# Weight-chunk splits on GpSimd issued in quarters, and GpSimd's two waits on the differential attention taken out

## The chip, the cores and the metric

One core of one Trainium2 chip runs the whole program. The metric is the device time of one execution in microseconds, as the median of several runs.

## The reference

Two transformer blocks over 512 tokens of width 1024, in float32. The part of the second block that the change touches, cut short:

```python
proj = jnp.dot(h, w_in[l])                      # [512, 1024] @ [1024, 8192]
rq, rk, rv, rg, dq, dk, dv, gate_r, gate_d = jnp.split(proj, IN_OFFSETS, axis=-1)
ret_out = jnp.dot(ro * jax.nn.silu(rg), w_ret_o[l])
# differential attention: 4 heads, two score maps each, 4 query blocks of 128
s = jnp.einsum('bqhcd,bkhcd->bhcqk', q, k) * scale          # causal
p = jax.nn.softmax(s, axis=-1)
a = p[:, :, 0] - lam * p[:, :, 1]
o = jnp.einsum('bhqk,bkhe->bqhe', a, v)
diff_out = jnp.dot(head_rms(o) * diff_norm * (1 - lambda_init), w_diff_o[l])
merged = jax.nn.sigmoid(gate_r) * ret_out + jax.nn.sigmoid(gate_d) * diff_out
x = x + g1 * jnp.dot(merged, w_out[l])
```

After it come a hierarchical mixture of experts and a last norm.

## The kernel before

Every large product is made of three fp32r matmuls (`three`, lines 264 to 266): each float32 operand is taken apart into a high part and the rest, and high by high, high by low and low by high are added in PSUM. A weight matrix is cut into chunks of 128 x 2048 floats (1 MB). SyncE loads a chunk into one of three `raw` buffers; a chunk's split writes the high part to `whi` (a copy that rounds to fp32r) and the rest to `wlo` (raw minus high), both double buffered; TensorE then runs 48 matmuls of 512 columns on it. A unit is the two chunks of 512 output columns.

GpSimd makes most of the splits (`split_chunk`): it waits until the chunk has landed, and until TensorE has used chunk n - 2, whose buffers it overwrites (`used[n - PAIR]`); it runs one `tensor_scalar` (L241) and, after a wait on the semaphore of its own copy, one `tensor_tensor` (L243). `stream_split(pool, upto)` issues the splits up to chunk `upto + 1`. In two stages ScalarE and VectorE make the splits instead.

The differential attention runs in two halves, of two heads each. For each half TensorE makes the queries, keys and values of the half (three units), then runs `attention(half)`: eight units of work j = 0 to 7, a head and a query block each. A unit j goes through this chain:

- TensorE: the scores (L1993), issued two units ahead.
- VectorE, one unit ahead (`maxima`): the causal mask added in PSUM (L2179), the row maximum from PSUM (L2182), and its negative (L2184, 128x2).
- ScalarE: two exponentials into `dif_p` (L2105).
- VectorE: the reciprocals of the sums (L2193, 128x2), the second times lambda (L2195, 128x1), the first map scaled (L2196), the second added to it (L2199). Their semaphore `dif` counts four steps a unit; the last is named "a".
- TensorE: the transposes of `dif_p` (L2005); ScalarE copies them to `dif_t` (L2116). After units 3 and 7 TensorE multiplies by the values (L2020), after which ScalarE reads the result out.

In VectorE's queue the order is: maxima of j + 1, then the four steps of j. Between its attention work TensorE has pieces of the product for the gate (`gate_piece`): they use two further chunks of the half, g0 and g1, whose splits GpSimd makes before the half's work is done. The piece (3, 0) in unit 4 is the last to use g0, and the piece (3, 1) in unit 5 is the last to use g1. After unit 7 and its values TensorE goes on to the next linear units, whose first two chunks are called c0 and c1 here (they are chunks g1 + 1 and g1 + 2): in the first half the next half's queries, in the second half `w_diff_o_2`.

GpSimd's program of this stage is

```python
for half in range(2):
    stream_split(pool, U_dif[half][1])
    pool.wait_ge(*dif.at("a", 8 * half + 7))
stream_split(pool, out_end)
```

so after g1 it waits until VectorE has made "a" of unit 7 of the half, and splits c0 and c1 only then. After the second half the merge follows: VectorE multiplies and adds (L2244, L2246) and writes the low parts for the last product (L2251), for which TensorE waits tile by tile.

Of the kernel before, what the change touches and what calls it, by code (L numbers as in the profile page):

```python
# [14 lines left out]
F32 = mybir.dt.float32  # L15
F32R = mybir.dt.float32r
I32 = mybir.dt.int32
ALU = mybir.AluOpType
# [109 lines left out]
def build(nc, IN, out):  # L128
    ctx = ExitStack()
    with ctx:  # L130
        names = {}

        def sem(name):
            return ctx.enter_context(nc.semaphore(name))
# [10 lines left out]
        def late(name):  # L145

            late_sems.append(late_ctx.enter_context(nc.semaphore(name)))
            return late_sems[-1]
# [6 lines left out]
        def place(name, at, shape, dtype=F32):  # L155
            n = int(np.prod(shape[1:]))
            assert at + n <= slab_floats, (name, at + n)
            names[name] = nc.alloc_sbuf_tensor_at(name, shape, dtype, offset=base + 4 * at)
            return names[name]
# [10 lines left out]
        raw = place("raw", o_raw, [P, RAW, CHUNK])  # L170
        whi = place("whi", o_whi, [P, PAIR, CHUNK], F32R)
        wlo = place("wlo", o_wlo, [P, PAIR, CHUNK], F32R)
# [24 lines left out]
        split_hi, split_done, chunk_used = sem("split_hi"), sem("split_done"), sem("chunk_used")  # L197
# [37 lines left out]
        def split_chunk(pool, n):  # L235
            _, rows, cols = chunks[n]
            w, r, s = rows * cols, n % RAW, n % PAIR
            pool.wait_ge(raw_full[r], 16 * (n // RAW + 1))
            if n >= PAIR:
                pool.wait_ge(*used[n - PAIR])  # L240
            nc.gpsimd.tensor_scalar(whi[:, s, 0:w], raw[:, r, 0:w], 1.0, 1.0, ALU.mult, ALU.mult).then_inc(split_hi, 1)  # L241
            pool.wait_ge(split_hi, n + 1)
            nc.gpsimd.tensor_tensor(wlo[:, s, 0:w], raw[:, r, 0:w], whi[:, s, 0:w].bitcast(F32),  # L243
                                    ALU.subtract).then_inc(split_done, 1)

        def chunk_high(act, n):

            _, rows, cols = chunks[n]
            w, r, s = rows * cols, n % RAW, n % PAIR
            act.wait_ge(raw_full[r], 16 * (n // RAW + 1))  # L250
            if n >= PAIR:
                act.wait_ge(*used[n - PAIR])
            nc.scalar.activation(whi[:, s, 0:w], raw[:, r, 0:w], ACT.Copy).then_inc(split_hi, 1)  # L253

        def chunk_low(dve, n):

            _, rows, cols = chunks[n]
            w, r, s = rows * cols, n % RAW, n % PAIR
            dve.wait_ge(split_hi, n + 1)
            nc.vector.tensor_tensor(wlo[:, s, 0:w], raw[:, r, 0:w], whi[:, s, 0:w].bitcast(F32), ALU.subtract).then_inc(split_done, 1)  # L260
# [108 lines left out]
        U_dif, U_gd, gd_chunks = [], [], []  # L369
# [33 lines left out]
        def stream_split(pool, upto_chunk):  # L403
            while done_split[0] < min(upto_chunk + PAIR, len(chunks)):
                split_chunk(pool, done_split[0])
                done_split[0] += 1
# [1473 lines left out]
        dif = Steps(late("dif_dve"), "inv", "lam", "a0", "a")  # L1880
# [53 lines left out]
        with phase() as block:  # L1934
# [18 lines left out]

            @block.gpsimd
            def _(pool):
                for half in range(2):
                    stream_split(pool, U_dif[half][1])
                    pool.wait_ge(*dif.at("a", 8 * half + 7))
                stream_split(pool, out_end)

            @block.tensor
# [981 lines left out]
```

## Time and profile before

| what | value |
| --- | --- |
| median of 3 runs | 2050.13 us (2045.96 to 2051.37) |
| the profiled execution | 2049.68 us, span 2047.8 us |
| TensorE matmuls, busy | 1946.3 us, 95% of the span |
| VectorE busy | 1348.2 us, 66% |
| ScalarE busy | 926.1 us, 45% |
| GpSimd busy | 511.9 us, 25% |
| mean granted TensorE clock | 0.976 |

The span is the time between the first and the last instruction of the profiled execution. A busy time is the time in which the engine had an instruction under way. An idle time comes with the instruction that ended it, the releaser. The granted clock is TensorE's, with 1.00 for 2.4 GHz and 0.50 for 1.2 GHz.

### The profile page before, as it was taken

The page shows a single profiled execution, that of the slowest core. Times are in us where ns is not written, and L with a number is a line of the kernel's source. Part 1 is how long each engine was busy: PE and PEld are TensorE (multiplying, and loading weights), DVE is VectorE, ACT ScalarE, POOL GpSimd, SP SyncE. Part 2 cuts the span into 40 slices and gives each one's busy share as a digit, 9 for nine tenths or more (in the row PEclk, how much of TensorE's full clock was granted, in tenths as well). Part 3 has the DMA queues.
Part 4 walks back from the last instruction along what each step waited for, and adds up shares of the span by engine and source line. Part 5 has one row for each costly group of instructions (what it writes and reads, how often), then busy time and mean ns, then how long its engine had stood idle before and what let it go on. Part 6 is the DMA issues. An engine that isn't in the chain of part 4 may idle for free. (4 is left out here: it accounts for less than half of the span.)

```text
span 2047.8 us, 24088 instructions
## 1 busy us (share of the span) xinstructions
PE 1946.3 (95%) x8922; PEld 1576.4 (77%) x8922; DVE 1348.2 (66%) x1423; ACT 926.1 (45%) x1005; POOL 511.9 (25%) x266
## 2 busy tenths in 40 slices
PE   7998889999999999999999999999999999999993
PEld 5876787888888878768887776887877888787882
DVE  5439756666664568342054563747988998999994
ACT  2235335322323451231003213235877887878873
POOL 3520013000000005526562543600122222222222
PEclk9999999999999989999999999989999999999996
DMA  5311102655653322343325261332999999999994
GB/s 172 110 62 62 35 21 86 209 178 197 204 175 120 107 90 71 102 146 103 103 86 223 83 247 44 125 134 85 370 361 372 358 367 365 383 374 377 369 360 154
DMA packets 115163, 388.51 MB, mean 190 GB/s; under 512 B 21333, under 2 KB 23668, under 8 KB 88334
## 3 DMA queue, kind: packets, MB, share of 16 engines
q1 hardware_dynamic: 98656, 353.00, 47.8%
q10 hardware_dynamic: 10382, 25.42, 3.9%
q0 software_dynamic: 6048, 9.03, 1.3%
q8 instruction: 52, 0.85, 0.2%
q14 instruction: 25, 0.20, 0.0%
HBM read 355.06 MB, written 45.35 MB: 196 GB/s over the span
## 5 line engine op out<-in xcount | busy, mean ns | idle before, releaser
L2859 DVE TENSOR_TENSOR m_lo<-m_raw,m_hi 128x2048 fp32r<-128x2048 f32 x200 | 449.3, 2286 | 12.1 <-ACT m_hi L2787 11.8
L2787 ACT ACTIVATE m_hi<-m_raw 128x2048 fp32r<-128x2048 f32 x200 | 383.3, 1920 | 105.4 <-DMA m_raw<-in_w_exp_gate_dram 62.7
L264 PE MATMUL ps<-xhi,whi 128*128 128x512 f32 x936 | 375.6, 401 | 11.9 <-DVE xlo L457 6.7
L266 PE MATMUL ps<-xhi,wlo 128*128 128x512 f32 x936 | 366.8, 392 | 0.0
L265 PE MATMUL ps<-xlo,whi 128*128 128x512 f32 x936 | 366.8, 392 | 0.0
L241 POOL TENSOR_SCALAR whi<-raw 128x2048 fp32r<-128x2048 f32 (+1 forms) x55 | 104.3, 1897 | 867.0 <-PE ps L266 728.9
L243 POOL TENSOR_TENSOR wlo<-raw,whi 128x2048 fp32r<-128x2048 f32 (+1 forms) x55 | 254.2, 4622 | 4.6
L264 PE MATMUL ps<-m_hi,xt_hi 128*128 128x512 f32 x544 | 218.7, 402 | 7.4 <-DVE xt_lo L2864 6.2
L264 PEld LDWEIGHTS ps<-xhi,whi 128*128 128x128 f32 x936 | 177.1, 189 | 56.1 <-issue 14.2
L265 PE MATMUL ps<-m_lo,xt_hi 128*128 128x512 f32 x544 | 215.8, 397 | 0.0
L266 PE MATMUL ps<-m_hi,xt_lo 128*128 128x512 f32 x544 | 214.3, 394 | 0.0
L265 PEld LDWEIGHTS ps<-xlo,whi 128*128 128x128 f32 x936 | 177.2, 189 | 38.8 <-issue 2.9
L266 PEld LDWEIGHTS ps<-xhi,wlo 128*128 128x128 f32 x936 | 177.0, 189 | 37.2
L264 PE MATMUL ps<-yhi,whi 128*128 128x512 f32 x448 | 176.0, 393 | 0.0
L266 PE MATMUL ps<-yhi,wlo 128*128 128x512 f32 x448 | 174.6, 390 | 0.0
L265 PE MATMUL ps<-ylo,whi 128*128 128x512 f32 x448 | 174.5, 390 | 0.0
L260 DVE TENSOR_TENSOR wlo<-raw,whi 128x2048 fp32r<-128x2048 f32 (+1 forms) x43 | 96.3, 2240 | 114.8 <-ACT whi L253 114.6
L253 ACT ACTIVATE whi<-raw 128x2048 fp32r<-128x2048 f32 (+1 forms) x41 | 76.7, 1870 | 178.5 <-PE ps L266 126.6
L264 PEld LDWEIGHTS ps<-m_hi,xt_hi 128*128 128x128 f32 x544 | 102.0, 188 | 33.5 <-issue 10.2
L266 PEld LDWEIGHTS ps<-m_hi,xt_lo 128*128 128x128 f32 x544 | 102.8, 189 | 24.1
L265 PEld LDWEIGHTS ps<-m_lo,xt_hi 128*128 128x128 f32 x544 | 102.6, 189 | 22.4
L2708 POOL TENSOR_TENSOR p_col<-p_col 128x1 f32<-128x1 f32 x34 | 42.3, 1243 | 273.8 <-ACT y_out L2806 273.8
(470 smaller groups left out, 3108.5 us busy)
## 6 DMA issues: line engine op xcount, KB each, us to landing
m_raw<-in_w_exp_gate_dram SPq DMA_DIRECT2D x68, 1024.0 KB, 6.1
m_raw<-in_w_exp_up_dram SPq DMA_DIRECT2D x68, 1024.0 KB, 6.5
m_raw<-in_w_exp_down_dram SPq DMA_DIRECT2D x68, 1024.0 KB, 6.5
raw<-in_w_in_dram SPq DMA_DIRECT2D x42, 1024.0 KB, 5.3
ada_w<-in_w_ada_dram ACTq DMA_DIRECT2D x48, 512.0 KB, 4.1
y_rows<-xhi SPq DMA_DIRECT2D x39, 512.0 KB, 10.2
raw<-in_w_up_dram SPq DMA_DIRECT2D x16, 1024.0 KB, 5.7
raw<-in_w_down_dram SPq DMA_DIRECT2D x16, 1024.0 KB, 5.2
```

What stands on the lines that cost most here:

```text
L241: nc.gpsimd.tensor_scalar(whi[:, s, 0:w], raw[:, r, 0:w], 1.0, 1.0, ALU.mult, ALU.mult).then_inc(split_hi, 1)
L243: nc.gpsimd.tensor_tensor(wlo[:, s, 0:w], raw[:, r, 0:w], whi[:, s, 0:w].bitcast(F32), ALU.subtract).then_inc(split_done, 1)
L253: nc.scalar.activation(whi[:, s, 0:w], raw[:, r, 0:w], ACT.Copy).then_inc(split_hi, 1)
L260: nc.vector.tensor_tensor(wlo[:, s, 0:w], raw[:, r, 0:w], whi[:, s, 0:w].bitcast(F32), ALU.subtract).then_inc(split_done, 1)
L264: nc.tensor.matmul(o, lh, rh, start=start, stop=False)
L265: nc.tensor.matmul(o, lh, rl, start=False, stop=False)
L266: return nc.tensor.matmul(o, ll, rh, start=False, stop=stop)
L2708: nc.gpsimd.tensor_tensor(p_col[:, 2:3], p_col[:, 0:1], p_col[:, 1:2], ALU.add)
L2787: nc.scalar.activation(m_hi[s][:], m_raw[s][:], ACT.Copy).then_inc(m_split, 1)
L2859: nc.vector.tensor_tensor(m_lo[s][:], m_raw[s][:], m_hi[s][:].bitcast(F32), ALU.subtract).then_inc(m_low, 1)
```

## The change

Each of a split's two instructions becomes four, over a quarter of the chunk's columns each (512 columns for a full chunk). Only the fourth signals, so the semaphores count as before: the four copies run, then the wait on the copy's semaphore, then the four subtractions. This holds for all splits that `split_chunk` makes, in both blocks. The copies of the very first two chunks (L846) and the splits on ScalarE and VectorE stay whole.

In the stage of the differential attention GpSimd's two waits on "a" of the last unit are gone. Its splits are issued in one go, and each waits only for its own chunk to land and for chunk n - 2 to be used.

```diff
--- before.py
+++ after.py
@@ -238,10 +238,14 @@
             pool.wait_ge(raw_full[r], 16 * (n // RAW + 1))
             if n >= PAIR:
                 pool.wait_ge(*used[n - PAIR])
-            nc.gpsimd.tensor_scalar(whi[:, s, 0:w], raw[:, r, 0:w], 1.0, 1.0, ALU.mult, ALU.mult).then_inc(split_hi, 1)
+            quarters = [slice(q * w // 4, (q + 1) * w // 4) for q in range(4)]
+            for q in quarters:
+                ins = nc.gpsimd.tensor_scalar(whi[:, s, q], raw[:, r, q], 1.0, 1.0, ALU.mult, ALU.mult)
+            ins.then_inc(split_hi, 1)
             pool.wait_ge(split_hi, n + 1)
-            nc.gpsimd.tensor_tensor(wlo[:, s, 0:w], raw[:, r, 0:w], whi[:, s, 0:w].bitcast(F32),
-                                    ALU.subtract).then_inc(split_done, 1)
+            for q in quarters:
+                ins = nc.gpsimd.tensor_tensor(wlo[:, s, q], raw[:, r, q], whi[:, s, q].bitcast(F32), ALU.subtract)
+            ins.then_inc(split_done, 1)
 
         def chunk_high(act, n):
 
@@ -1953,9 +1957,6 @@
 
             @block.gpsimd
             def _(pool):
-                for half in range(2):
-                    stream_split(pool, U_dif[half][1])
-                    pool.wait_ge(*dif.at("a", 8 * half + 7))
                 stream_split(pool, out_end)
 
             @block.tensor
```

## Rows read from the trace of the kernel before

**Rows 1.** The page: TensorE busy, share of the span, instructions.

```profile
PE 1946.3 (95%) x8922; PEld 1576.4 (77%) x8922; DVE 1348.2 (66%) x1423; ACT 926.1 (45%) x1005; POOL 511.9 (25%) x266
```

**Rows 2.** Waits of TensorE, whole span: us in total, times, longest.

```profile
PE ps L2005 <- DVE dif_p L2199: 5.6, 2, 2.8
...
PE ps L264 <- DVE xlo L2251: 0.9, 1, 0.9
```

**Rows 3.** GpSimd groups by form: busy us, mean ns | idle before.

```profile
L243 POOL TENSOR_TENSOR wlo<-raw,whi 128x2048 fp32r<-128x2048 f32 x53 | 249.4, 4706 | 4.4
L241 POOL TENSOR_SCALAR whi<-raw 128x2048 fp32r<-128x2048 f32 x53 | 102.2, 1929 | 855.4 <-PE ps L266 717.3 <-DVE dif_p L2199 72.5 <-PE ps L1122 65.6
...
L243 POOL TENSOR_TENSOR wlo<-raw,whi 128x1024 fp32r<-128x1024 f32 x2 | 4.8, 2396 | 0.2
L241 POOL TENSOR_SCALAR whi<-raw 128x1024 fp32r<-128x1024 f32 x2 | 2.1, 1046 | 11.6 <-PE ps L266 11.6
```

**Rows 4.** Timeline of GpSimd: start us, us, instruction [idle before, releaser].

```profile
1088.19 1.90 POOL L241 TENSOR_SCALAR whi<-raw 128x2048 fp32r<-128x2048 f32 x1 [4.28 <-PE ps L266]
1090.17 4.60 POOL L243 TENSOR_TENSOR wlo<-raw,whi 128x2048 fp32r<-128x2048 f32 x1
1131.02 1.90 POOL L241 TENSOR_SCALAR whi<-raw 128x2048 fp32r<-128x2048 f32 x1 [36.25 <-DVE dif_p L2199]
...
1152.00 1.91 POOL L241 TENSOR_SCALAR whi<-raw 128x2048 fp32r<-128x2048 f32 x1 [7.97 <-PE ps L266]
1153.99 4.92 POOL L243 TENSOR_TENSOR wlo<-raw,whi 128x2048 fp32r<-128x2048 f32 x1
```

**Rows 5.** Timeline of VectorE, first attention half, its start.

```profile
1091.20 3.60 DVE L2184 TENSOR_SCALAR dif_v<-dif_v 128x2 f32<-128x2 f32 x1
...
1095.29 0.35 DVE L2199 SCALAR_TENSOR_TENSOR dif_p<-dif_p,dif_v 128x128 f32<-128x128 f32 x1
```

**Rows 6.** Timeline of VectorE, after the first half.

```profile
1152.63 1.81 DVE L1899 TENSOR_TENSOR ylo<-dif_q,yhi 128x512 fp32r<-128x512 f32 x1 [0.70 <-ACT yhi L1911]
1154.37 5.10 DVE L1896 SCALAR_TENSOR_TENSOR dif_q<-dif_o,small,fq 128x512 f32<-128x512 f32 x1
```

**Rows 7.** Timeline of TensorE, first attention half.

```profile
1095.95 0.27 PE L2005 MATMUL ps<-cbase,dif_p 128*128 128x128 f32 x1
...
1109.20 4.58 PE L2020 MATMUL ps<-dif_t,fv 128*128 128x512 f32 x16 [0.69 <-ACT dif_t L2116]
...
1121.90 0.39 PE L266 MATMUL ps<-xhi,wlo 128*128 128x512 f32 x1
...
1127.67 0.52 PE L2005 MATMUL ps<-cbase,dif_p 128*128 128x128 f32 x3 [0.56 <-ACT dif_t L2116]
1130.99 1.11 PE L2005 MATMUL ps<-cbase,dif_p 128*128 128x128 f32 x4 [2.79 <-DVE dif_p L2199]
1132.79 6.35 PE L2020 MATMUL ps<-dif_t,fv 128*128 128x512 f32 x16 [0.69 <-ACT dif_t L2116]
1138.89 0.48 PE L264 MATMUL ps<-xhi,whi 128*128 128x512 f32 x1
```

**Rows 8.** Timeline of VectorE, last units of the first half.

```profile
1125.89 0.17 DVE L2184 TENSOR_SCALAR dif_v<-dif_v 128x2 f32<-128x2 f32 x1
...
1126.68 0.62 DVE L2199 SCALAR_TENSOR_TENSOR dif_p<-dif_p,dif_v 128x384 f32<-128x384 f32 x1
...
1129.59 0.16 DVE L2195 TENSOR_TENSOR dif_v<-dif_v,small 128x1 f32<-128x1 f32 x1
1129.66 0.48 DVE L2196 TENSOR_SCALAR dif_p<-dif_p,dif_v 128x512 f32<-128x512 f32 x1
1130.18 0.75 DVE L2199 SCALAR_TENSOR_TENSOR dif_p<-dif_p,dif_v 128x512 f32<-128x512 f32 x1
```

**Rows 9.** Busy time by engine in a stretch, granted clock, DMA share.

```profile
1132.00:1134.00 2.00, 1.31 (x3) 0.70 (x3) 0.00 (x0) 0.60 (x1) 1.92 (x2) 0.50 0.00 0
```

**Rows 10.** Timeline of VectorE, during the merge.

```profile
1305.80 5.09 DVE L2251 TENSOR_TENSOR xlo<-merged,xhi 128x512 fp32r<-128x512 f32 x1
```

## The prediction

> **What bounds the kernel now.** I read the page first. TensorE runs matmuls for 1946.3 of 2047.8 us [rows 1]: it is the bound, and another engine costs time only where TensorE stands still for it. So the second view is the list of TensorE's waits. Two of them belong to stages with GpSimd splits: in the attention halves TensorE waits for "a" of unit 7, 5.6 us in two waits, once a half, and in the merge it waits 0.9 us for the last low tile [rows 2]. The third view is GpSimd's groups by form and its timeline. In the linear stages a split starts as soon as TensorE frees a buffer, the copy takes 1.90 us and the subtraction 4.60, and GpSimd then idles 4.28 us until the next buffer comes free [rows 4]: a split is ready that long before TensorE wants it. The copy of the first chunk after a half starts at 1131.02, 0.1 us after "a" of unit 7, behind an idle time of 36.25 us [rows 4]; this is the wait that goes.
>
> The fourth view is the timeline of VectorE beside that of GpSimd, and the prediction hangs on it. The negative of a row maximum is 128x2 and takes 0.17 us when GpSimd is idle [rows 8]. The one that starts at 1091.20 takes 3.60 us and ends at 1094.80 [rows 5], just after GpSimd's subtraction, which ran from 1090.17 to 1094.77 [rows 4]. After the first half the same shows in larger instructions: L1899 takes 1.81 us and ends 0.5 us after the copy ends at 1153.91, and L1896, which is next in the queue at 1154.37, takes 5.10 us and ends 0.6 us after the subtraction ends at 1158.91 [rows 4, 6]. So VectorE instructions of these kinds wait for the end of the GpSimd instruction that is under way. And they take turns: when L1899 had gone through at the end of the copy, the subtraction (0.3 us longer than its undisturbed 4.60) went next, and L1896 waited for all of it.
>
> **What the change does to the splits.** The cost of an instruction that is not in its columns comes from the two sizes [rows 3, 4]: copy 1.046 us for 1024 columns against 1.90 for 2048, so 0.19 fixed; subtraction 2.396 against 4.60, so 0.19 fixed. A quarter of 512 columns then takes 0.62 us (copy) or 1.29 us (subtraction). A split goes from 6.50 to 7.64 us, +1.14; if instructions in a row overlap their fixed parts it is +0, with quarters of 0.48 and 1.15. In the linear stages this lies in the 4.28 us of idle time, of which 3.1 are left. If the cover were gone, each of 55 splits would cost what it is late.
>
> **The start of a half.** g1 is split from 1088.19 on. Now VectorE waits once, for the whole subtraction, and is then alone; "a" of unit 0 is there at 1095.64 [rows 5], and TensorE transposes at 1095.95 [rows 7]. With quarters the subtraction ends at 1095.9 and its four pieces meet the negative (1), the product with lambda, the scaling and the last addition one after the other: each gets through at the end of one quarter and the next has to wait for the next quarter. Laid out: quarters end at 1092.2, 1093.6, 1094.9 and 1096.5 with VectorE's shares between them, "a" comes at 1096.85, 1.2 us later. With quarters of 1.15 us it is 1095.6, no change. I take +0.6 per half, ends 0 and 1.2. So cutting the instruction does not shorten this chain: it has four members to be held up.
>
> **The end of a half.** This is where the moved splits go. Gate piece (3, 0) ends with the matmul that starts at 1121.90 [rows 7], so GpSimd may start c0 at about 1122.46 (the matmul's end at 1122.29 and, an estimate, 0.17 us more; the copy at 1131.02 came 0.09 us after its releaser) instead of 1131.02. Whole, c0 would run to 1129; in quarters its copies end at 1124.93 and its subtractions at 1126.30, 1127.6, 1129.0 and 1130.3 undisturbed. c1 follows at once (g1 is used up by 1127). Into this fall VectorE's steps for units 6 and 7 [rows 8]:
>
> - The negative (7), at 1125.89, waits for the end at 1126.30: ready at 1126.42, +0.5. ScalarE's exponentials (7) want it later than that, so nothing moves.
> - The lambda product (6) waits to 1127.69, the scaling (6) to 1129.07 (0.41 us long), the addition (6) to 1130.7. "a" of unit 6 is ready at 1131.3 and not at 1126.68 + 0.62 = 1127.30. TensorE's transposes (6), at 1127.67, have only 0.4 us in hand.
> - Behind them in VectorE's queue stands unit 7. Its lambda product (0.16), scaling (0.48) and addition (0.75) now meet the copy quarters of c1, which began when (6) was through: 1132.0, 1133.1, 1134.4. "a" of unit 7 comes at 1134.4 and not at 1130.18 + 0.75 = 1130.93: +3.5.
>
> The transposes (7) and the values stand behind this, and nothing else is in TensorE's queue. TensorE's 2.79 us wait [rows 7] grows by as much. With the shorter quarters the same layout gives +2.5. I take 3.0 per half. The lower bound is that of one wait for a subtraction quarter and no taking of turns, +1.3; the upper one is 3.5 for this mechanism.
>
> **The clock in the gap.** After its idle time TensorE runs the 16 value matmuls at a granted clock of 0.50 [rows 9], 1.2 GHz: they begin at 1132.79 and the next linear matmul at 1138.89, 6.10 us (the row's 6.35 less 0.25 of overlap), against 4.58 less the same overlap, 4.33, for the 16 after unit 3 [rows 7]. A longer gap can lengthen the slow stretch. At worst all 16 run at half speed, 8.7 us, +2.6; at best the stretch moves along, 0. I take +0.8 per half.
>
> **What the change gives.** That c0 and c1 are split sooner is worth nothing: c0, started at 1131.02, is ready at 1137.5 by its two durations, and TensorE wants it at 1138.89 [rows 4, 7]; c1 is wanted a whole chunk after that. SyncE's next loads, which wait for these splits, are issued up to 8 us sooner, into a stretch whose DMA share is 0.00 [rows 9]. In the merge L2251 stands 5.09 us at 1305.80 behind a whole subtraction [rows 10], and TensorE later waits 0.9 us [rows 2]. Quarters let the tiles through in smaller steps, but there two instructions a tile take turns with eight quarters, and the split that TensorE wants next comes up to 1 us later than its time. Ends -0.9 and +0.9; I take -0.4. In the other stages that have splits TensorE does not wait for VectorE today, so shorter holds are worth nothing.
>
> **Sum.** Two halves of 0.6 + 3.0 + 0.8 = 4.4 us make 8.8, less 0.4: +8.4 us. The profiled execution took 2049.68 us, 0.45 below the median of 2050.13. That gives 2058 us.
>
> The Trainium skill ("SBUF — State Buffer", Who interferes with whom) says the same of the pair of ports that the two engines share: an instruction with two SBUF inputs, or one in a two-port mode, holds it or waits for it as a whole. It adds that an instruction with at most one SBUF input outside these modes passes freely. By that rule the reciprocal does not wait; no row here shows one inside a GpSimd instruction. If it did wait, each unit's chain would have one more member, and the sum would be some 2 us higher. The page does not say who is next when both wait.
>
> **The rivals.**
>
> *Single waits.* VectorE, once through, keeps its turn for the rest of its chain, or the quarters of GpSimd leave room. Then the end of a half costs 1.3 us, its start 0.3, and the clock nothing: 3.2 - 0.4, about 2052.5. For it: only few places of the trace show a second wait right behind a first. Against it: L1896 is one, and its wait was a whole subtraction.
>
> *GpSimd keeps its turn between quarters.* Its next quarter is already queued when one ends, so VectorE waits for all four, as it did for the whole instruction. Then the negative (7) waits to 1130.3, the lambda product (6) for c1's copies to 1132.8, the scaling (6) for c1's subtractions to 1138, and "a" of unit 7 comes at about 1140.4: +9.5 per half, 2069 us. Against it: between two whole GpSimd instructions VectorE does get through [rows 4, 6], though there GpSimd waited for its own semaphore in between.
>
> *Faster.* The quarters free the chains behind which TensorE stands, and c0 doesn't disturb the end of the half. The price is the merge's 0.9 us and 0.3 per half at 1095.95, together -1.5, 2048.5. It decides if c0's split still starts after "a" of unit 7, for instance because its load is late; the point is 1131. Against it: c0's raw buffer came free with the split of the chunk before g0, so the load could be issued before 1088 and has 30 us.
>
> *Nothing changes:* GpSimd is held by another wait. The wait for TensorE's use of g0 does hold it, but only to 1122.4, as worked out.
>
> **How the numbers follow.** A change below 0.3% (6.1 us) can hardly be told from none. Forecast (turns are taken, +6 to +15) 0.48; single waits (+1 to +6) 0.29; GpSimd keeps its turn 0.12; faster or no effect 0.11, of which a half may come out beyond 0.3% for a reason not seen here. Slower by over 0.3%: 0.46 of the forecast and the 0.12, 0.58. Faster by over 0.3%: 0.05. Within: 0.37. The range starts below the faster rival, 2048, and its upper end takes the upper bounds of the forecast, 2 x (1.2 + 3.5 + 2.6) + 0.9 = 15.5, 2065, and a little towards the third case: 2068.
>
> **What would show it.** On the timeline of GpSimd, copy quarters of about 0.6 us and subtraction quarters of 1.2 to 1.3, and c0 starting 8 to 9 us sooner after each half's unit 5. In VectorE's timeline L2195, L2196 and L2199 of units 6 and 7 at 0.5 to 1.9 us each, and no L2184 of 3.60. In TensorE's waits L2005 behind L2199 at 10 to 13 us and not 5.6. The linear stages keep their period of 10.88 us. The prediction is wrong if TensorE's wait at the end of the halves stays below 3.5 us, if VectorE's instructions run through between quarters without turns, or if the linear stages' periods grow, which would mean that splits are late in every chunk.

## The result and the profile after

The changed kernel is slower: the ratio of its time to that of the kernel before is 1.0028, with a 95% interval of 1.0018 to 1.0038 (20 runs of each; medians 2054.74 and 2046.57 us). That is +5.7 us, 3.7 to 7.8. The two medians lie further apart, 8.2 us, and the ratio of the two means is 1.0034; so the size is known to 2 or 3 us only, and its sign is clear. The predicted +8.4 lies just above the interval; the changed kernel's median of 2054.7 us lies within the predicted range.

The page of the changed kernel, its top:

```profile
span 2052.0 us, 24418 instructions
...
PE 1953.0 (95%) x8922; PEld 1584.0 (77%) x8922; DVE 1289.3 (63%) x1423; ACT 927.0 (45%) x1005; POOL 580.1 (28%) x596
```

TensorE has as many matmuls as before, is busy 6.7 us longer with them, and is still the bound [rows 1]; GpSimd's time went from 512 to 580 us and its instructions from 266 to 596. TensorE's waits, whole span:

```profile
PE ps L2006 <- DVE dif_p L2200: 10.0, 4, 3.4
```

The wait for "a" is 10.0 us in four waits and was 5.6 in two; the wait for the last low tile of the merge is gone from the list [rows 2]. GpSimd's groups by form, and its timeline at the end of the first half:

```profile
L247 POOL TENSOR_TENSOR wlo<-raw,whi 128x512 fp32r<-128x512 f32 x212 | 284.7, 1374 | 4.4
L243 POOL TENSOR_SCALAR whi<-raw 128x512 fp32r<-128x512 f32 x212 | 140.1, 687 | 789.3 <-PE ps L270 723.7 <-PE ps L1126 65.6
```

```profile
1125.45 2.36 POOL L243 TENSOR_SCALAR whi<-raw 128x512 fp32r<-128x512 f32 x4 [26.80 <-PE ps L270]
1127.90 5.09 POOL L247 TENSOR_TENSOR wlo<-raw,whi 128x512 fp32r<-128x512 f32 x4
1132.96 3.26 POOL L243 TENSOR_SCALAR whi<-raw 128x512 fp32r<-128x512 f32 x4
1136.31 4.92 POOL L247 TENSOR_TENSOR wlo<-raw,whi 128x512 fp32r<-128x512 f32 x4
```

Four undisturbed copies take 2.36 us and four subtractions 5.03 to 5.09, a split 7.5 us (the median of 53); 7.64 was worked out. One quarter takes 0.62 and 1.29 us, as worked out, and begins 0.04 us before the one ahead of it ends. c0 starts 0.17 us after the end of the matmul that frees its buffer (1124.89 plus 0.39, below), and c1 right behind it, so both moved ahead of the end of the half. The linear stages keep their period of 10.88 us, and no split there or elsewhere takes longer than 10.2. The copies of c1 took 3.26 us and not 2.36: VectorE was in between. VectorE in the same stretch, from the negative (7) on:

```profile
1128.88 0.34 DVE L2185 TENSOR_SCALAR dif_v<-dif_v 128x2 f32<-128x2 f32 x1
1129.13 0.15 DVE L2194 RECIPROCAL dif_v<-dif_v 128x2 f32<-128x2 f32 x1
1129.32 1.13 DVE L2196 TENSOR_TENSOR dif_v<-dif_v,small 128x1 f32<-128x1 f32 x1
1130.37 1.50 DVE L2197 TENSOR_SCALAR dif_p<-dif_p,dif_v 128x384 f32<-128x384 f32 x1
1131.90 1.50 DVE L2200 SCALAR_TENSOR_TENSOR dif_p<-dif_p,dif_v 128x384 f32<-128x384 f32 x1
...
1133.51 0.37 DVE L2196 TENSOR_TENSOR dif_v<-dif_v,small 128x1 f32<-128x1 f32 x1
1133.81 0.93 DVE L2197 TENSOR_SCALAR dif_p<-dif_p,dif_v 128x512 f32<-128x512 f32 x1
1134.78 0.97 DVE L2200 SCALAR_TENSOR_TENSOR dif_p<-dif_p,dif_v 128x512 f32<-128x512 f32 x1
```

These answer to [rows 8], with this profile 2.99 us later at the end of unit 5. The reader is to see what each instruction takes against what it took before: the lambda product (6) 1.13 against 0.16, the scaling (6) 1.50 against 0.41, the addition (6) 1.50 against 0.62. Each waited for the end of a subtraction quarter, and each time the next quarter had gone in between. No negative of a row maximum takes longer than 0.88 us now; the longest were 3.60. Unit 7 then meets the shorter copies of c1: 0.37, 0.93, 0.97 against 0.16, 0.48, 0.75. The reciprocal at 1129.13 takes its 0.15 us, but it falls on the seam between two subtraction quarters (the first ends at 1129.19) and so shows little. A clear case is in the run with halves below: one of 0.15 us inside a subtraction that is under way. By the Trainium skill's rule ("SBUF — State Buffer", Who interferes with whom) an instruction with one SBUF input outside the two-port modes passes freely; that trace agrees, 0.15 us as undisturbed.

TensorE, the rows that answer to [rows 7]:

```profile
1124.89 0.39 PE L270 MATMUL ps<-xhi,wlo 128*128 128x512 f32 x1
...
1133.46 0.90 PE L2006 MATMUL ps<-cbase,dif_p 128*128 128x128 f32 x3 [3.36 <-DVE dif_p L2200]
1135.80 1.12 PE L2006 MATMUL ps<-cbase,dif_p 128*128 128x128 f32 x4 [1.44 <-DVE dif_p L2200]
1137.60 7.33 PE L2021 MATMUL ps<-dif_t,fv 128*128 128x512 f32 x16 [0.69 <-ACT dif_t L2117]
1144.68 0.48 PE L268 MATMUL ps<-xhi,whi 128*128 128x512 f32 x1
```

A stretch by itself. Its columns are the stretch, its length, the busy time and instructions of PE, PEld, DVE, ACT and POOL, the granted clock, the DMA share and GB/s:

```profile
1134.00:1138.00 4.00, 1.87 (x7) 1.11 (x6) 1.71 (x2) 1.09 (x2) 3.92 (x5) 0.50 0.83 262
```

Transposes (7) are 10.91 us behind the last matmul of piece (3, 0), and were 9.09. The values begin at a granted clock of 0.50, as before [rows 9], and take 7.08 us until the next linear matmul (6.10 before). The loads have moved too, into this stretch (DMA share 0.83, and 0.00 in [rows 9]); no experiment moves them alone.

How late TensorE is against its own trace of before, at the same instructions, in two profiles of the changed kernel (the second is from an experiment below):

| place | first | second |
| --- | --- | --- |
| end of unit 5, first half | 2.99 | 0.39 |
| transposes (7) | 4.81 | 2.20 |
| first linear matmul after it | 5.79 | 3.01 |
| transposes (7), second half | 7.62 | 4.81 |
| first linear matmul after it | 7.23 | 4.35 |
| the merge's last low tile | 6.14 | 3.26 |
| first router matmul (next stage) | 5.24 | 2.43 |
| after the 64 router matmuls | 8.34 | 5.52 |

The first line is not the change's. About 2 us of it arise between 307 and 322 us: the first profile has a wait of 2.2 us for a low tile where the second has 0.4, and right behind it a granted clock of 0.57 (320 to 324 us) where the second has 1.00. The second profile is 0.39 late at the end of unit 5. The steps that repeat are +1.82 at the end of each half, the values' clock (+0.98 and +0.81 in the first half, -0.39 and -0.46 in the second), -1.09 in the merge, -0.9 and -0.8 between the merge's last low tile and the first router matmul, and +3.1 in the router's matmuls. The last two were not in the prediction.

### The profile page after: what moved, and what is told of

Read it like the earlier page. It is cut to its first block and busy times, and to the rows that moved or that the text cites. A ratio compares the mean times of both kernels' runs of the same rounds, so it can differ in the third digit from the quotient of the medians.

```text
span 2052.0 us, 24418 instructions
## 1 busy us (share of the span) xinstructions
PE 1953.0 (95%) x8922; PEld 1584.0 (77%) x8922; DVE 1289.3 (63%) x1423; ACT 927.0 (45%) x1005; POOL 580.1 (28%) x596
## 5 line engine op out<-in xcount | busy, mean ns | idle before, releaser
L268 PE MATMUL ps<-xhi,whi 128*128 128x512 f32 x936 | 375.0, 401 | 10.2 <-DVE xlo L461 6.3
L243 POOL TENSOR_SCALAR whi<-raw 128x512 fp32r<-128x512 f32 (+1 forms) x220 | 143.2, 677 | 799.2 <-PE ps L270 733.5
L247 POOL TENSOR_TENSOR wlo<-raw,whi 128x512 fp32r<-128x512 f32 (+1 forms) x220 | 290.4, 1351 | 4.6
```

Of the source, the lines that this page charges most:

```text
L243: ins = nc.gpsimd.tensor_scalar(whi[:, s, q], raw[:, r, q], 1.0, 1.0, ALU.mult, ALU.mult)
L247: ins = nc.gpsimd.tensor_tensor(wlo[:, s, q], raw[:, r, q], whi[:, s, q].bitcast(F32), ALU.subtract)
L268: nc.tensor.matmul(o, lh, rh, start=start, stop=False)
```

## The experiments

Each was timed beside the kernel before, and a ratio is that of an experiment's time to it. An edit is to the changed kernel, where nothing else is said. "Waits for a" is TensorE's wait for VectorE's "a", in all.

**The two waits alone.** One part of the change, in the kernel before, splits left whole:

```diff
-for half in range(2):
-    stream_split(pool, U_dif[half][1])
-    pool.wait_ge(*dif.at("a", 8 * half + 7))
 stream_split(pool, out_end)
```

> Only GpSimd's two waits are taken out; every split stays one copy and one subtraction. Taking turns: the instructions of VectorE in units 6 and 7 now wait for whole subtractions of c0 and c1 (4.6 us each), the negative (7) for that of c0, the lambda product (6) for c1's copy, the scaling (6) for c1's subtraction. Laid out, 'a' of unit 7 comes about 7 us later than before in each half, and the kernel takes 14 to 18 us more than before, so more than the whole change. Rival, the quarters themselves are what costs (longer splits): no change against before. Rival, splitting sooner costs by moving the loads, whatever the size of an instruction: the same +6 us as the whole change.

Ratio 1.0049 (1.0031 to 1.0068). TensorE's waits, and VectorE at the end of the first half:

```profile
PE ps L2002 <- DVE dif_p L2196: 17.8, 2, 8.9
```

```profile
1127.81 3.13 DVE L2181 TENSOR_SCALAR dif_v<-dif_v 128x2 f32<-128x2 f32 x1
...
1131.04 1.74 DVE L2192 TENSOR_TENSOR dif_v<-dif_v,small 128x1 f32<-128x1 f32 x1
...
1133.15 4.73 DVE L2196 SCALAR_TENSOR_TENSOR dif_p<-dif_p,dif_v 128x384 f32<-128x384 f32 x1
```

17.8 us in place of 5.6. The negative (7) takes 3.13 us, up to the end of c0's subtraction, the lambda product 1.74, up to the end of c1's copy, and the addition (6) 4.73, the whole subtraction of c1. (Laid out was that the scaling (6) would meet it; that one got through before it.) In the trace TensorE is 15 us late at the merge. By the times it is +10 us, 6 to 14, less than the 14 to 18 expected; the whole change, timed with it, is +3.5, and the two intervals just touch (0.6 to 6.6). So the loss comes with the waits that were taken out, and the quarters make it smaller. That the quarters alone are what costs falls. That the size of a piece doesn't matter falls by the waits, 17.8 against 10.0 us.

**The quarters alone.** GpSimd's two waits are put back into the changed kernel:

```diff
+for half in range(2):
+    stream_split(pool, U_dif[half][1])
+    pool.wait_ge(*dif.at("a", 8 * half + 7))
 stream_split(pool, out_end)
```

> Splits in quarters, GpSimd's two waits kept. Taking turns: the end of a half is as before (TensorE waits 5.6 us there in all), the start of a half costs 0 to 0.2 us, and the merge's wait of 0.9 us is gone: -1 to 0 us. Rival, the quarters are what costs: +4 to +6 us, with a period of the linear stages over 10.88 us or waits of TensorE for GpSimd in the trace.

Ratio 0.9996 (0.9980 to 1.0012). Waits for "a" are 5.6 us in two waits, the merge's wait is gone, and TensorE is 1.13 us ahead of before behind the merge. It is 0.65 us behind after the router's matmuls: they take 13.51 us and not 10.42, by the granted clock of this stretch. First this kernel, then the kernel before, where the granted clock is 0.99 from 1358.2 to 1361.6 us and 0.50 behind it:

```profile
1356.00:1369.00 13.00, 13.00 (x64) 13.00 (x62) 3.94 (x7) 5.63 (x10) 0.95 (x1) 0.50 0.96 385
```

```profile
1358.00:1368.00 10.00, 10.00 (x64) 10.00 (x63) 3.21 (x6) 4.90 (x9) 0.95 (x1) 0.67 1.01 421
```

**The quarters alone, once more,** the same kernel:

> The kernel with quarters and the two waits kept, once more. Its first profile and those of the whole change have the 64 router matmuls at 13.5 us and not 10.4, all of it at a granted clock of 0.50. If that goes with the quarters, this profile has 13.5 us again and the kernel is +1 to +3 us over before; if it is chance of the execution, 10.4 us may as well come, and the kernel is within 2 us of before.

Ratio 1.0018 (1.0005 to 1.0030), and 13.51 us again. The two results of one kernel overlap between 1.0005 and 1.0012: the quarters by themselves cost about 0.1% or nothing. Both profiles of this kernel and both of the changed one have the long router stretch; those of eighths and of the moved piece with the whole change have it too (13.51, 13.52), the other eight of fourteen have 10.2 to 10.7, four of them with smaller pieces. So it comes back with a kernel and not by chance of the execution, as far as four profiles can show, but it does not go with quarters as such. Nor does it go simply with when TensorE gets there. Arriving 2.4 and 5.2 us later than before (the changed kernel) the stretch is long, arriving 3.6 us later (c1 held back, below) it is short.

**c1 held back,** c0 not; to the changed kernel this adds the waits one chunk later:

```diff
-stream_split(pool, out_end)
+for half in range(2):
+    stream_split(pool, U_dif[half][1] + 1)
+    pool.wait_ge(*dif.at("a", 8 * half + 7))
+stream_split(pool, out_end)
```

> The whole change, but GpSimd waits for 'a' of unit 7 between c0 and c1 and not before c0. Taking turns: unit 6 is as late as with the change, but unit 7 meets no split: its three instructions run undisturbed behind 'a' of unit 6, so 'a' of unit 7 comes 1.0 us later than before and not 1.8; with the clock +1 to +3.5 us over before. Rival, the quarters are what costs: +6 us as with the whole change. Rival, any split before the end of the half costs, by its share: half of the change, +3 us, with both units' instructions slower.

Ratio 1.0008 (0.9993 to 1.0023). VectorE, the three steps of unit 7:

```profile
1134.70 0.16 DVE L2199 TENSOR_TENSOR dif_v<-dif_v,small 128x1 f32<-128x1 f32 x1
1134.78 0.48 DVE L2200 TENSOR_SCALAR dif_p<-dif_p,dif_v 128x512 f32<-128x512 f32 x1
1135.29 0.75 DVE L2203 SCALAR_TENSOR_TENSOR dif_p<-dif_p,dif_v 128x512 f32<-128x512 f32 x1
```

```profile
PE ps L2009 <- DVE dif_p L2203: 7.4, 3, 3.4
```

They take 0.16, 0.48 and 0.75 us again, while those of unit 6 are as with the change (1.13, 1.50, 1.50). The transposes (7) come 1.05 us later than before and not 1.82; waits for "a" 7.4 us. Each split costs through the unit that it meets. The third theory, that half the splits would slow both units, falls. This is shown by the trace; the times (-1.4 to +4.7 us) do not tell this kernel from the one before nor from the changed one.

**The changed kernel again,** timed beside the waits alone, the first run of the quarters alone and c1 held back:

> The changed kernel once more, on the chip and in the rounds of the other three: +4 to +8 us over before, with TensorE's waits for 'a' at 10 us in four waits.

Ratio 1.0017 (1.0003 to 1.0032), waits for "a" 10.0 us in four waits. That is +3.5 us, 0.6 to 6.6, whose middle is below the 4 to 8 expected; it agrees with the first result.

**Eighths for quarters:**

```diff
-quarters = [slice(q * w // 4, (q + 1) * w // 4) for q in range(4)]
+quarters = [slice(q * w // 8, (q + 1) * w // 8) for q in range(8)]
```

> The whole change with eighths for quarters: sixteen instructions a split. Taking turns: as many instructions of VectorE are held up, each for at most 0.35 us (copy) or 0.7 us (subtraction) and not 0.6 or 1.3, so TensorE's waits for 'a' at the end of the two halves come down from 10 us to 7.5 to 8.5 us (before: 5.6), and the kernel lies 0 to 4 us over before. Rival, what counts is that c0 and c1 are split during units 6 and 7, whatever their pieces: waits of 10 us and +6 us as with quarters. Rival, instructions of GpSimd cost by their number: splits of over 9 us, TensorE waiting in the linear stages, over +8 us.

Ratio 1.0081 (1.0060 to 1.0101), +16.6 us: the expected 0 to 4 was wrong by over 12 us. GpSimd's groups, and TensorE's waits from 870 to 1345 us:

```profile
L247 POOL TENSOR_TENSOR wlo<-raw,whi 128x256 fp32r<-128x256 f32 x424 | 317.8, 785 | 4.4
L243 POOL TENSOR_SCALAR whi<-raw 128x256 fp32r<-128x256 f32 x424 | 176.4, 446 | 728.8 <-PE ps L270 663.4 <-PE ps L1126 65.3
```

```profile
PE ps L2006 <- DVE dif_p L2200: 9.2, 4, 2.8
PE ps L268 <- POOL wlo L247: 3.9, 5, 2.5
```

The subtraction takes 785 ns for a piece and the copy 446 in the mean. From its first copy to its last subtraction a split takes 9.0 us (median), but some take more than the period of 10.88 us, the longest 13.1, and the periods of the linear stages are up to 13.1 us. The rival had it right: TensorE now waits for GpSimd, 6.4 us in seven waits over the whole span, 2.5 us of it in the merge, and the granted clock is 0.58 in the 4 us behind that. Not all of the time is this. Of the 15 us that TensorE is late at the end of the trace, 4.3 are there before the first half's end, 2.5 come in the two halves, 3.8 in the merge and 3.1 in the router. The waits for "a" did fall, to 9.2 us, but by less than 0.7 us pieces should bring, perhaps since the longer split meets more of the chain.

**Halves for quarters:**

```diff
+quarters = [slice(q * w // 2, (q + 1) * w // 2) for q in range(2)]
```

> The whole change with halves for quarters (copies of 1.05 us, subtractions of 2.40). Taking turns, laid out: the negative (7) waits to 1127.0, the lambda product (6) to 1129.5, the scaling (6) and the addition (6) for the two copies of c1, the lambda product (7) and the scaling (7) for its two subtractions; 'a' of unit 7 comes at about 1139 and not at 1130.9. So TensorE's waits at the end of the two halves are 18 to 23 us, as with whole splits (19.1), and nowhere near the middle of 10.0 (quarters) and 19.1: +8 to +16 us. Rival, the delay goes with the size of the piece: between the two, waits of 13 to 14 us.

Ratio 1.0068 (1.0045 to 1.0090), and the wait:

```profile
PE ps L2006 <- DVE dif_p L2200: 18.9, 4, 4.8
```

```profile
1134.84 2.11 DVE L2196 TENSOR_TENSOR dif_v<-dif_v,small 128x1 f32<-128x1 f32 x1
1136.88 2.64 DVE L2197 TENSOR_SCALAR dif_p<-dif_p,dif_v 128x512 f32<-128x512 f32 x1
1139.56 0.75 DVE L2200 SCALAR_TENSOR_TENSOR dif_p<-dif_p,dif_v 128x512 f32<-128x512 f32 x1
```

18.9 us, as laid out (18 to 23), and not the 13 to 14 between quarters and whole. (For whole splits that text says 19.1; the trace has 17.8.) The lambda product (7) waits for c1's first half subtraction, the scaling (7) for its second, as written down beforehand, and the addition (7) is free. "a" of unit 7 comes some 1.6 us sooner than laid out. This is the sharpest test of the account of turns: what counts is how many instructions of the chain meet a piece, times the piece.

The same run has the clear case of a reciprocal inside a subtraction. VectorE's queue, then GpSimd's:

```profile
1134.66 0.15 DVE L2194 RECIPROCAL dif_v<-dif_v 128x2 f32<-128x2 f32 x1
```

```profile
1134.41 4.82 POOL L247 TENSOR_TENSOR wlo<-raw,whi 128x1024 fp32r<-128x1024 f32 x2
```

**The gate piece (3, 1) moved behind the transposes (5),** in the kernel before:

```diff
-elif 3 <= j <= 5:
-    gate_piece(half, 2 if j == 3 else 3, 1 if j == 5 else 0)
+elif 3 <= j <= 4:
+    gate_piece(half, j - 1, 0)
 turn(j)
+if j == 5:
+    gate_piece(half, 3, 1)
...
-elif j == 5:
+elif j == 6:
     gate_out(half, 3)
```

> The kernel before, with the gate piece (3, 1) run after the transposes (5) instead of ahead of them, and ScalarE's reading of its result after the copy (6): nothing left out. It is a test of what the gap at the end of a half costs with its slow clock. If the exponentials (7) wait for the transposes (5) alone, they start up to 1.8 us sooner, the 2.7 us of the piece lie in the gap, and TensorE's waits for 'a' fall from 5.6 to about 2 to 3 us; with a shorter gap the value matmuls may keep the full clock, up to 2 us more in each half: -3 to -7 us. Rival, the gap is set by VectorE's chain and not by the transposes: 0 us.

Ratio 0.9973 (0.9956 to 0.9990), -2 to -9 us:

```profile
PE ps L2005 <- DVE dif_p L2201: 3.1, 4, 1.3
...
PE ps L264 <- POOL wlo L243: 0.7, 1, 0.7
```

Waits for "a" are 3.1 us. Counted from the end of piece (3, 0) and set against the kernel before, TensorE reaches the transposes (7) 1.8 us sooner and the values 2.3 us sooner, in either half. The next linear matmul comes 1.0 us sooner in the first half and 3.8 us in the second: in the second half a new wait of 0.7 us has come, since TensorE now wants c0 before GpSimd has it. The clock gives less back in the one half than in the other: from the first value matmul to the next linear one it is 7.4 and 5.2 us (0.7 of waiting in the latter), and was 6.1 and 6.7.

**The same with quarters,** GpSimd's waits kept (this edit and that of the quarters alone):

> The moved gate piece with the splits in quarters and GpSimd's two waits kept: the gain of the moved piece and the merge's 1.1 us, -4 to -8 us. If quarters cost anything of themselves it shows as less than the moved piece alone gives.

Ratio 0.9979 (0.9965 to 0.9992). The wait for GpSimd is larger, since a split in quarters takes 1 us longer:

```profile
PE ps L268 <- POOL wlo L247: 3.1, 2, 1.5
```

Here the held-back start of c0, which cost nothing in the kernel before, has a price.

**The same with the whole change** (this edit in the changed kernel):

> The moved gate piece with the whole change. Taking turns: the steps of units 6 and 7 meet the split of c0 as with the change, whatever TensorE does in between, so 'a' of unit 7 comes no sooner than with the change: +2 to +6 us over before, and 6 to 12 us over the kernel with the waits kept. Rival, the waits cost little once the gap has cover: within 2 us of the kernel with the waits kept.

Ratio 1.0024 (1.0008 to 1.0041); waits for "a" 10.0 us, exactly as without the moved piece. The cover is of no use while the chain on VectorE is held up.

**c0's copy early, its subtraction held back,** in the kernel before with the moved piece:

```diff
 pool.wait_ge(split_hi, n + 1)
+if n in held:
+    pool.wait_ge(*held[n])
...
 for half in range(2):
-    stream_split(pool, U_dif[half][1])
-    pool.wait_ge(*dif.at("a", 8 * half + 7))
+    held[U_dif[half][1] + PAIR] = dif.at("a", 8 * half + 7)
 stream_split(pool, out_end)
```

> Whole splits and the moved gate piece; GpSimd makes the copy of c0 as soon as the buffer is free and waits for 'a' of unit 7 between that copy and the subtraction. Between 1122.5 and 1124.4 VectorE has no instruction that waits for GpSimd, so the chain of units 6 and 7 is untouched, TensorE's waits for 'a' stay at 3.1 us, and c0 is ready 1.9 us sooner: the waits for GpSimd's subtraction (0.7 us with the moved piece alone) are gone. -4 to -8 us against before, 0 to 1 us better than the moved piece alone. Rival, any early split costs: waits for 'a' above 4 us.

Ratio 0.9981 (0.9958 to 1.0004). Waits for "a" stay at 3.1 us, those for GpSimd are gone. The time is not told apart from that of the moved piece alone, nor quite from before. Its twelve times fall into two groups, four of 2036.8 to 2039.8 us and eight of 2045.7 to 2057.7, and the trace is of one of the four.

In this trace the clock does not fall at the end of a half. The values take 4.34 us in either half, as after unit 3, though TensorE still waits 1.3 us for "a" ahead of them:

```profile
1132.40:1136.70 4.30, 3.99 (x14) 2.42 (x15) 0.00 (x0) 0.26 (x1) 4.30 (x2) 1.00 0.00 0
```

With the moved piece alone, and the same wait, it was 7.4 us in the first half (granted clock 0.57 over 1134 to 1142 us) and 5.2 in the second (1.00 over 1252 to 1262). So most of what this trace gains over that one at the end of the halves is the clock in the first; why it holds here and not there is open.

And this kernel with the splits in quarters (one line, as in the change):

> The same with quarters: the waits for GpSimd, 3.1 us with moved piece and quarters, come down to 0 to 1 us, the merge's wait is gone too, and waits for 'a' stay at 3.1 us. -6 to -10 us against before, the best of all kernels here. Rival, as above.

Ratio 0.9968 (0.9953 to 0.9983), -3 to -10 us, the best lower bound of all. The page and TensorE's waits:

```profile
span 2041.8 us, 24420 instructions
```

```profile
PE ps L2012 <- DVE dif_p L2208: 3.1, 4, 1.3
```

No wait for GpSimd and none for the merge is left in these stages, and the values take 4.34 us here too. This version beats the changed kernel and the one before; that it beats the moved piece alone (0.9973) is not shown.

## Why the prediction was right

**The mechanism held.** VectorE's negative, lambda product, scaling and addition wait for the GpSimd instruction under way, and the two engines take turns between pieces. The trace after, the run with halves and the one with c1 held back show it from three sides. Single waits would have left the addition (6) at 0.62 us (it took 1.50); GpSimd keeping its turn would have given +9.5 us per half (+1.8 measured).

**The start of a half: +0.6 predicted, 0 measured.** VectorE's chain was cut up as laid out:

```profile
1094.07 0.88 DVE L2185 TENSOR_SCALAR dif_v<-dif_v 128x2 f32<-128x2 f32 x1
...
1095.05 1.14 DVE L2196 TENSOR_TENSOR dif_v<-dif_v,small 128x1 f32<-128x1 f32 x1
1096.11 1.39 DVE L2197 TENSOR_SCALAR dif_p<-dif_p,dif_v 128x128 f32<-128x128 f32 x1
1097.54 1.26 DVE L2200 SCALAR_TENSOR_TENSOR dif_p<-dif_p,dif_v 128x128 f32<-128x128 f32 x1
```

Four waits in place of one of 3.4 us, and "a" of unit 0 comes at 1098.80, 3.16 us later than in [rows 5] where the profile as a whole is 2.99 us later: 0.17 us. The transposes (0) are no later at all (1098.94, 2.99 after [rows 7]). The quarters were as long as laid out, 1.29 and 0.62 us, and followed each other every 1.25 and 0.58 us, nearer the upper of the two layouts. What was laid out wrong is VectorE's share between them: the lambda product ended 0.02 us after the quarter that it waited for, the scaling 0.08 and the addition 0.15, where alone they take 0.16, 0.28 and 0.35.

**The end of a half: +3.0 predicted, +1.82 measured.** This is the term that was mis-sized. "a" of unit 6 came 3.1 us later, laid out as 4.0; unit 7's three steps lost 0.9 us together, laid out as 1.7 (3.1 from "a" to "a" against their own 1.39). The layout put the undisturbed quarters 1.3 us apart, where they follow each other every 1.22 to 1.25, and added VectorE's instructions to them nearly in full. In the trace the lambda product (6) ended 0.01 us after its quarter, the scaling (6) 0.22 and the addition (6) 0.41, of 0.16, 0.41 and 0.62. In unit 7 the scaling met a whole copy quarter, the lambda product and the addition only part of one.

**The clock: +0.8 predicted, +0.9 in the first half and -0.4 in the second.** The mean of +0.2 lies near the lower bound of 0. The same gap has two prices; what decides between them is not shown.

**The merge: -0.4 predicted, -1.09 measured,** just beyond the better of the two ends. The wait for the last tile went, and no split was late. With eighths the worse case came, beyond the other end: 2.5 us of waiting there.

**That nothing is won by splitting sooner** was right for this kernel. It depends on where TensorE's next work stands: with the gate piece moved, the late c0 costs 0.7 us whole and 3.1 in quarters.

**What the sum left out, and luck.** By steps, the terms that were in the sum make 2 x (1.82 + 0.2) - 1.09 = +3.0, and not +8.4. Two steps were not in it: -0.9 between the merge and the router, and the router's slow stretch, +3.1. Together that is +5.2, beside a measured +5.7. So the total came out near by luck: the end of a half was over-sized by 1.2 us each time, the start and the clock by 0.6 each, and the router, which was in no term, made up for much of it. The forecast's own terms come to +3.0, next to the +2.8 of the rival of single waits. What decides between the two is VectorE's timeline, not the time.

Why TensorE is granted half the clock through all of the router's 64 matmuls in some kernels and not in others stays open, and with it whether these 3.1 us belong to this change. Behind the router the two profiles differ. In the first one TensorE's lateness goes from 8.34 us down to 3.35 at the program's end, in the second from 5.53 to 5.48.

## What to carry to other kernels

Ask of an instruction on GpSimd how many instructions of a waiting chain on VectorE will meet it, not only how long it is: cutting it into pieces bounds each wait but lets the chain wait once a piece, so with several short dependent steps a cut may change nothing, and half-way sizes can be as bad as none (halves 18.9 us of waits, whole 17.8, quarters 10.0). Keep such splits away from the chain, or start only the part that meets nothing: here the copy, before the chain, and the subtraction behind it. And look for work that can fill the gap; moving one gate piece gained 2 to 9 us, while neither part of the change gained anything by itself that the times show.

## What the runs showed that was not expected

- The number of GpSimd instructions sets a bound of its own: from its first copy to its last subtraction a split takes 6.6 us whole, 7.0 in halves, 7.5 in quarters and 9.0 in eighths (medians), against a period of 10.88 us. The longest take 7.2, 8.1, 10.2 and 13.1 us, so only eighths run over.
- The 64 router matmuls took 13.5 us at a granted clock of 0.50 in six profiles and 10.2 to 10.7 us (0.67 over the stretch shown) in the other eight, the same within each of the two kernels that were profiled twice. The difference lies in the first half of these matmuls, which in the eight run at the full clock. 3 us is as much as all terms of the forecast came to.
- Whole splits at the end of the halves cost 15 us in the trace and 6 to 14 by the times; two traces of the changed kernel differ by 2.6 us before the change can matter much. One trace is good to some us only.
- With c0's copy early, the value matmuls kept the full clock in both halves (4.34 us, against 6.1 and 6.7 before), though TensorE waited as long ahead of them as with the moved piece alone.
